# A copy ahead of another copy: the order of small vector and scalar work between attention items of a two-block transformer, one core

## The chip, the cores and the metric

The kernel runs on one core of one Trainium2 chip. The metric is the device time of one launch in microseconds (us), lower is better.

## The reference

Two transformer blocks run one after the other on 512 tokens of width 1024, all in fp32. The first has two layers, each with a dilated attention (three groups, dilations 1, 4 and 16) beside a latent attention (MLA) and one output projection. The second has two feed-forward parts around a mixer of a gated recurrence and a windowed attention. What matters here:

```python
def first_block(...):
    for layer in range(DEPTH):                      # DEPTH = 2
        h = rms_norm(x, norm_g[layer])
        p = h @ w_in[layer]
        c_q, c_kv, k_r, gate_a, dil_qkv, gate_b = jnp.split(p, split_points, axis=-1)
        a = mla_attention(c_q, c_kv, k_r, ...) * jax.nn.silu(gate_a)
        b = dilated_attention(dil_qkv, cos_d, sin_d) * jax.nn.silu(gate_b)
        x = x + jnp.concatenate([a, b], axis=-1) @ w_out[layer]

def banded_attention(q, k, v, half):                # once for each of the three groups
    s = jnp.einsum('nbqhd,nbkhd->nbhqk', qp, kw).astype(jnp.float32) * (Dh ** -0.5)
    s = jnp.where(valid[None, :, None], s, -jnp.inf)
    m = jnp.max(s, axis=-1, keepdims=True)
    e = jnp.exp(s - m)
    l = jnp.sum(e, axis=-1, keepdims=True)
    o = jnp.einsum('nbhqk,nbkhd->nbqhd', (e / l).astype(v.dtype), vw)
```

## The kernel before

Every large product is made of three fp32r matmuls (high part by high part, and the two products with one low part), so TensorE (PE) has most of the work. VectorE (DVE) and ScalarE (ACT) split the weights into high and low parts, and do the small work of the attentions. All order is written out by hand: each engine has a program of its own (`_(pe)`, `_(act)`, `_(dve)`), instructions of an engine run in the order in which they are written, and semaphores tie the engines together.

An attention is a list of *items*. An item is one block of 128 queries (`t` = 0 to 3) of a pair of heads (`b` = 0, 1). A dilated attention (`("dil", L, hh)`, four of them: two layers, two halves of the heads) has 8 items in two groups of four, a latent one (`("mla", L)`, two of them) has 16 items in four groups of four. The first item of a group has `first`, the last one `last`. Counted from the attention's first item, I call them item 0, item 1 and so on; item 4 of a dilated attention is the first of its second group.

For an item of a dilated attention the steps are:

- **scores** (PE, L1371): 16 small products into two PSUM banks, one for each head. `acc_ready` tells of each head.
- **minima** (DVE, `maxima`, L2606): `least` adds the mask, scales by a negative number and takes the least value, in two halves for each head, so four for an item. Each shows in the trace as a custom instruction and a read of the accumulator (into `NAT` for the first half, `RES` for the second). The second half of each head raises `nm_ready`.
- **exponentials** (ACT, `exp_of_item`, L1952 and L1955): two for each head, into `PR`; the second raises `p_ready` of that head.
- **turn** (PE, L1387): the exponentials are transposed into PSUM banks 4 and 5; `t_ready` tells of each head.
- **turned halves** (`turned(n)`): DVE copies bank 4 into `PT` (L2635), ACT copies bank 5 (L1973); they raise `pt_dve` and `pt_act`.
- **values** (PE, L1419): 16 products of `PT` with the values, into banks 6 and 7, where the four items of a group gather; raises `pv_done`.
- **result**, once for each group: DVE copies bank 6 (L2657) and ACT bank 7 (L1980) into `ARENA`, which frees the banks for the next group. The values of a group's first item wait for both copies (`results_taken`).

PE's order in a dilated attention, for n = 1, 2, ...: scores(n+1), values(n-1), turn(n). So at n = 4 it does scores(5), values(3), turn(4), and at n = 5 scores(6), values(4), turn(5); the values(4) are the first of the new group.

A latent item has one maximum for each head (`reduce_max`, L2617), one exponential for each (L1948), the same turned halves, and PE's order is scores(n+1), turn(n), values(n-1). Its result is a gated product on DVE (L2650, L2653), for which PE first transposes widened sums (L1400, `spread_sums`; DVE takes the reciprocal at L2641, ACT widens it at L2007). While its items run, DVE also does two further kinds of work: `stack_low` (L2706) builds low parts of later queries (behind the turned half of items 2, 3 and others up to 7: behind items 6 and 7 there is one each), and `lo_of_value` (L2664) makes the low part `CATM` of a group that is already done, for the output projection that comes behind the attention. The three places of `lo_of_value` within the loop are set by the tuple `(6, 13, 14)`.

Of the kernel before, what the change touches and what calls it, by code (L numbers as in the profile page):

```python
# [29 lines left out]
ACT = mybir.ActivationFunctionType  # L30
AX = mybir.AxisListType

P = 128
S = 512
D = 1024
NT = S // P
# [24 lines left out]
NEG = -1e30  # L61
# [299 lines left out]
def build_program(nc, a, out):  # L361

    pl = make_plan()
    ctx = ExitStack()
    with ctx:
# [169 lines left out]
        def bank(i, n=1):  # L535
            return PS[:, i * S:(i + n) * S]
# [51 lines left out]
        p_ready = sem("p_ready")  # L588
# [1244 lines left out]
        def _(act):  # L1833
# [100 lines left out]
            def ready(key):  # L1934
                act.wait_ge(acc_ready, pl.acc[key])

            def exp_of_item(n, heads=(0, 1)):
                it = pl.items[n]
                kind, t, j = it["kind"], it["t"], it["j"]
                for b in heads:  # L1940
                    act.wait_ge(nm_ready, 2 * n + 1 + b)
                    if n >= 2:
                        act.wait_ge(t_ready, 2 * n - 3 + b)
                    sc = bank(2 * pl.pair["item", n] + b)
                    pr = PR[:, n % 2, b * S:(b + 1) * S]
                    if kind == "mla":
                        h = 2 * j + b
                        last = nc.scalar.activation(pr, sc, ACT.Exp, bias=NMM[:, h, t:t + 1], scale=1.0,  # L1948
                                                    accum_out=LSM[:, h, t:t + 1])
                    elif kind == "dil":  # L1950
                        hh, h = it["hh"], 2 * it["jj"] + b
                        nc.scalar.activation(pr[:, 0:2 * P], sc[:, 0:2 * P], ACT.Exp,  # L1952
                                             bias=NAT[:, hh, 0, 0, t, h:h + 1], scale=-1.0,
                                             accum_out=NAT[:, hh, 1, 0, t, h:h + 1])
                        last = nc.scalar.activation(pr[:, 2 * P:], sc[:, 2 * P:], ACT.Exp,  # L1955
                                                    bias=RES[:, hh, t, 0, h:h + 1], scale=-1.0,
                                                    accum_out=RES[:, hh, t, 1, h:h + 1])
                    else:
                        w = min(t + 1, 2) * P
                        for u in range(2):  # L1960
                            h = 4 * j + 2 * u + b
                            last = nc.scalar.activation(pr[:, u * 2 * P:u * 2 * P + w], sc[:, u * 2 * P:u * 2 * P + w],
                                                        ACT.Exp, bias=SNM[:, h, t:t + 1], scale=-1.0,
                                                        accum_out=SLS[:, h, t:t + 1])
                    last.then_inc(p_ready, 1)
# [44 lines left out]
            def attention(name, filler):  # L2010
                n0, n1 = pl.item_at[name]
                mla = name[0] == "mla"
                if not mla:
                    table(ACT.Exp)
                exp_of_item(n0)
                exp_of_item(n0 + 1)
                filler()
                for n in range(n0, n1):
                    more = n0 + 1 < n + 1 < n1
                    if more:  # L2020
                        exp_of_item(n + 1, (0, 1) if mla else (0,))
                    turned(n)
                    if mla and pl.items[n]["last"]:
                        sums_wide(pl.items[n])
                    if n > n0 and pl.items[n - 1]["last"] and not mla:
                        result(pl.items[n - 1])
                    if more and not mla:
                        exp_of_item(n + 1, (1,))
                    if n > n0 + 1 and pl.items[n - 2]["last"] and mla:
                        hi_of_value(("mla", name[1], pl.items[n - 2]["j"]))  # L2030
                if mla:
                    hi_of_value(("mla", name[1], HEADS // 2 - 1))
                else:
                    result(pl.items[n1 - 1])
                act.wait_ge(w_hi, pl.chunk[filler_of[name]] + 3)
# [412 lines left out]
        def _(dve):  # L2448
# [35 lines left out]
            def ready(key):  # L2484
                dve.wait_ge(acc_ready, pl.acc[key])
# [118 lines left out]
            def least(sc, add, first, out_):  # L2604

                return nc.vector.tensor_tensor_reduce(out=sc, in0=sc, in1=add, scale=-HD_SCALE, scalar=first,  # L2606
                                                      op0=ALU.add, op1=ALU.min, accum_out=out_)

            def maxima(n):
                it = pl.items[n]  # L2610
                kind, t, j = it["kind"], it["t"], it["j"]
                for b in range(2):
                    ready(("item", n, b))
                    sc = bank(2 * pl.pair["item", n] + b)
                    if kind == "mla":
                        h = 2 * j + b
                        last = nc.vector.reduce_max(NMM[:, h, t:t + 1], sc, AX.X, negate=True)  # L2617
                    elif kind == "dil":
                        hh, h = it["hh"], 2 * it["jj"] + b
                        least(sc[:, 0:2 * P], MASK[:, t, :], -2 * NEG, NAT[:, hh, 0, 0, t, h:h + 1])  # L2620
                        last = least(sc[:, 2 * P:], MASK[:, NT, :], -2 * NEG, RES[:, hh, t, 0, h:h + 1])
                    else:
                        w = min(t + 1, 2) * P
                        for u in range(2):
                            h = 4 * j + 2 * u + b
                            last = least(sc[:, u * 2 * P:u * 2 * P + w], BIAS[:, h, 256 - w:256], NSK[:, h:h + 1],
                                         SNM[:, h, t:t + 1])
                    last.then_inc(nm_ready, 1)

            def turned(n):  # L2630
                it = pl.items[n]
                dve.wait_ge(t_ready, 2 * n + 2)
                if n >= 2:
                    dve.wait_ge(pv_done, n - 1)
                nc.vector.tensor_copy(used_half(it, PT[:, n % 2, 0:S]), used_half(it, bank(4))).then_inc(pt_dve, 1)  # L2635
# [7 lines left out]
            def result(it):  # L2643

                n, j = it["n"], it["j"]
                if it["kind"] == "mla":
                    g = NT * it["L"] + j
                    dve.wait_ge(rlt_ready, g + 1)
                    dve.wait_ge(gate_a_ready, it["L"] + 1)
                    tt(GA[:, j, :], GA[:, j, :], bank(7), ALU.mult).then_inc(gated_a, 1)  # L2650
                    dve.wait_ge(gated_a, g + 1)
                    dve.wait_ge(pv_done, n + 1)
                    tt(GA[:, j, :], GA[:, j, :], bank(6), ALU.mult).then_inc(o_dve, 1)  # L2653
                    return
                dve.wait_ge(pv_done, n + 1)
                dst = OUN[:, j, 0, :] if it["kind"] == "dil" else OSU[:, 2 * j, :]
                nc.vector.tensor_copy(dst, bank(6)).then_inc(o_dve, 1)  # L2657

            def lo_of_value(key):

                kind, L, j = key
                dve.wait_ge(cat_hi, pl.val[key])
                cat, src = (CATM, GA) if kind == "mla" else (CATD, GB)
                tt(cat[:, j, 1, :], src[:, j, :], cat[:, j, 0, :].bitcast(F32), ALU.subtract).then_inc(cat_lo, 1)  # L2664
# [45 lines left out]
            def attention(name, filler=None):  # L2710
                n0, n1 = pl.item_at[name]
                mla = name[0] == "mla"
                maxima(n0)
                maxima(n0 + 1)
                if filler:
                    filler()
                for n in range(n0, n1):
                    it = pl.items[n]
                    if n0 + 1 < n + 1 < n1:
                        maxima(n + 1)  # L2720
                    turned(n)
                    if mla and heads_to_stack(name, n):
                        stack_low(name, heads_to_stack(name, n))
                    if mla and it["last"]:
                        sums_spread(it)
                    if n > n0 and pl.items[n - 1]["last"]:
                        result(pl.items[n - 1])
                    if mla and n - n0 in (6, 13, 14):
                        lo_of_value(("mla", name[1], (6, 13, 14).index(n - n0)))
                result(pl.items[n1 - 1])  # L2730
                if mla:
                    lo_of_value(("mla", name[1], HEADS // 2 - 1))
                dve.wait_ge(w_split, pl.chunk[filler_of[name]] + 3)
# [679 lines left out]
```

## Time and profile before

| | |
|---|---|
| median of 3 runs | 2043.9 us (2043.89 to 2044.02) |
| the profiled execution: its time | 2043.58 us |
| its span in the profile | 2041.8 us |
| PE matmul busy | 2022.4 us, 99% of the span |
| DVE busy | 1323.6 us, 65% |
| ACT busy | 911.6 us, 45% |

The span is the stretch that the profiler sees; 1.8 us of the profiled execution lie around it. The profiled execution is 0.3 us under the median of the runs. Idle time of PE is what a change can win here; busy shares of DVE and ACT are averages over the whole kernel, and are much higher within an attention.

### The profile page before, as it was taken

The page shows a single profiled execution, that of the slowest core. Times are in us where ns is not written, and L with a number is a line of the kernel's source. Part 1 is how long each engine was busy: PE and PEld are TensorE (multiplying, and loading weights), DVE is VectorE, ACT ScalarE, POOL GpSimd, SP SyncE. Part 2 cuts the span into 40 slices and gives each one's busy share as a digit, 9 for nine tenths or more (in the row PEclk, how much of TensorE's full clock was granted, in tenths as well). Part 3 has the DMA queues.
Part 4 walks back from the last instruction along what each step waited for, and adds up shares of the span by engine and source line. Part 5 has one row for each costly group of instructions (what it writes and reads, how often), then busy time and mean ns, then how long its engine had stood idle before and what let it go on. Part 6 is the DMA issues. An engine that isn't in the chain of part 4 may idle for free.

```text
span 2041.8 us, 31282 instructions
## 1 busy us (share of the span) xinstructions
PE 2022.4 (99%) x13047; PEld 1720.3 (84%) x13047; DVE 1323.6 (65%) x1784; ACT 911.6 (45%) x1444; POOL 130.2 (6%) x127
## 2 busy tenths in 40 slices
PE   9999999999999999999999999999999999999998
PEld 7888878788888877789999888787788888999987
DVE  6456478845556577667898547786653437898633
ACT  5252245733151436545545437464632247545423
POOL 0110010400010101300000001001000001000001
PEclk9999999999999999999999999999999999999999
DMA  6332322123313311132332233334023323242321
GB/s 196 114 94 62 103 64 86 43 63 102 109 59 88 120 45 63 43 124 83 92 116 83 104 133 106 102 117 131 22 82 103 100 86 114 83 125 83 104 103 62
DMA packets 158832, 189.49 MB, mean 93 GB/s; under 512 B 4386, under 2 KB 148836, under 8 KB 158564
## 3 DMA queue, kind: packets, MB, share of 16 engines
q1 hardware_dynamic: 155092, 176.51, 27.4%
q0 software_dynamic: 3424, 10.90, 1.7%
q8 instruction: 104, 1.70, 0.4%
q14 instruction: 36, 0.29, 0.0%
q10 hardware_dynamic: 176, 0.07, 0.0%
HBM read 182.20 MB, written 7.36 MB: 93 GB/s over the span
## 4 chain that ended last, share of the span: by engine, by line
PE 95%; DVE 3%; ACT 1%; issue 1%; DMA 0%; DVEq 0%; SPq 0%; ACTq 0%
PE PS L1208 27%; PE PS L1210 26%; PE PS L1209 26%; PE PS L1419 4%; PE PS L1371 3%; PE PS L1387 2%; PE PS L1220 1%; PE PS L1216 1%; PE PS L1217 1%; DVE PT L2635 1%; PE PS L1315 1%; PE PS L1582 0%; PE PS L1656 0%; DVE QRS L2706 0%; PE PS L1344 0%
## 5 line engine op out<-in xcount | busy, mean ns | idle before, releaser
L1208 PE MATMUL PS<-UH,WH 128*128 128x512 f32 (+1 forms) x1472 | 533.8, 363 | 0.9 <-DVE UL L3067 0.9
L1210 PE MATMUL PS<-UH,WL 128*128 128x512 f32 (+1 forms) x1472 | 527.4, 358 | 0.0
L1209 PE MATMUL PS<-UL,WH 128*128 128x512 f32 (+1 forms) x1472 | 527.3, 358 | 0.0
L1861 ACT ACTIVATE WH<-WS 128x2048 fp32r<-128x2048 f32 x104 | 199.6, 1919 | 612.5 <-PE PS L1210 588.8
L2481 DVE TENSOR_TENSOR WL<-WS,WH 128x2048 fp32r<-128x2048 f32 x104 | 238.0, 2289 | 257.4 <-ACT WH L1861 257.3
L1208 PEld LDWEIGHTS PS<-UH,WH 128*128 128x128 f32 x1472 | 278.2, 189 | 47.2 <-issue 6.1
L1210 PEld LDWEIGHTS PS<-UH,WL 128*128 128x128 f32 x1472 | 278.2, 189 | 41.1
L1209 PEld LDWEIGHTS PS<-UL,WH 128*128 128x128 f32 x1472 | 278.4, 189 | 38.6
L1419 PE MATMUL PS<-PT,ARENA 128*64 128x128 f32 x1248 | 85.8, 279 | 7.6 <-DVE PT L2635 2.7
L1419 PEld LDWEIGHTS PS<-PT,ARENA 128*64 128x64 f32 x1248 | 67.0, 136 | 22.7 <-DVE PT L2635 13.6
L1208 PE MATMUL PS<-WH,UH 128*128 128x512 f32 (+1 forms) x224 | 84.0, 375 | 0.2 <-issue 0.2
L1209 PE MATMUL PS<-WL,UH 128*128 128x512 f32 (+1 forms) x224 | 83.8, 374 | 0.0
L1210 PE MATMUL PS<-WH,UL 128*128 128x512 f32 (+1 forms) x224 | 83.8, 374 | 0.0
L1208 PE MATMUL PS<-S12H,WH 128*128 128x256 f32 x288 | 81.5, 283 | 0.0
L1209 PE MATMUL PS<-S12L,WH 128*128 128x256 f32 x288 | 81.5, 283 | 0.0
L1210 PE MATMUL PS<-S12H,WL 128*128 128x256 f32 x288 | 81.5, 283 | 0.0
L1208 PE MATMUL PS<-S34Hf,WH 128*128 128x256 f32 x288 | 81.5, 283 | 0.0
L1209 PE MATMUL PS<-S34Lf,WH 128*128 128x256 f32 x288 | 81.5, 283 | 0.0
L1210 PE MATMUL PS<-S34Hf,WL 128*128 128x256 f32 x288 | 81.5, 283 | 0.0
L2088 ACT ACTIVATE WH<-RAW 128x1024 fp32r<-128x1024 f32 x60 | 63.2, 1055 | 37.2 <-PE PS L1210 37.2
L2814 DVE TENSOR_TENSOR WL<-RAW,WH 128x1024 fp32r<-128x1024 f32 x60 | 73.0, 1220 | 8.1 <-ACT WH L2088 8.1
L2635 DVE COPY PT<-PS 128x512 f32<-128x512 f32 (+1 forms) x80 | 53.9, 673 | 26.7 <-PE PS L1387 25.6
(393 smaller groups left out, 4070.9 us busy)
## 6 DMA issues: line engine op xcount, KB each, us to landing
WS<-in_w_in SPq DMA_DIRECT2D x50, 1024.0 KB, 5.3
WS<-in_ffn_w SPq DMA_DIRECT2D x46, 1024.0 KB, 5.3
RAW<-in_ffn_w SPq DMA_DIRECT2D x20, 1024.0 KB, 7.9
WS<-in_w_in SPq DMA_DIRECT2D x22, 512.0 KB, 4.4
WS<-in_w_out SPq DMA_DIRECT2D x8, 1024.0 KB, 5.1
WS<-in_w_gate SPq DMA_DIRECT2D x8, 1024.0 KB, 5.4
WS<-in_w_attn_out SPq DMA_DIRECT2D x4, 1024.0 KB, 5.1
WS<-in_w_lru_out SPq DMA_DIRECT2D x4, 1024.0 KB, 5.0
```

What stands on the lines that cost most here:

```text
L1208: nc.tensor.matmul(dst, sh, mh, start=start, stop=False, skip_group_check=True)
L1209: nc.tensor.matmul(dst, sh, ml, start=False, stop=False, skip_group_check=True)
L1210: return nc.tensor.matmul(dst, sl, mh, start=False, stop=stop, skip_group_check=True)
L1216: nc.tensor.matmul(dst, sh, mh, start=start, stop=False, skip_group_check=True)
L1371: last[b] = nc.tensor.matmul(acc[:, c0:c0 + w], q, k, start=start, stop=True, skip_group_check=True)
L1387: last = nc.tensor.transpose(turned_half(bank(4 + r), 4 * b + k), PR[rows_of(r), n % 2, b * S + k * P:b * S + (k + 1) * P], IDN[rows_of(r) ...
L1419: last = nc.tensor.matmul(dst, v, turned_block(n, k), start=start, stop=stop, skip_group_check=True)
L1861: nc.scalar.activation(WH[:, c % 2, 0:kt * n], staged(c, kt * n), ACT.Copy).then_inc(w_hi, 1)
L2088: nc.scalar.activation(group_slot(WH, f, g), group_source(i, j), ACT.Copy).then_inc(grp_hi, 1)
L2481: tt(WL[:, c % 2, 0:kt * n], staged(c, kt * n), WH[:, c % 2, 0:kt * n].bitcast(F32), ALU.subtract).then_inc(w_split, 1)
L2635: nc.vector.tensor_copy(used_half(it, PT[:, n % 2, 0:S]), used_half(it, bank(4))).then_inc(pt_dve, 1)
L2814: tt(group_slot(WL, f, g), group_source(i, j), group_slot(WH, f, g).bitcast(F32), ALU.subtract).then_inc(grp_lo, 1)
```

## The change

In each dilated attention, around item 4 alone (`n > n0` and `first`), both DVE and ACT get an order of their own. DVE does three of the four minima of item 5, then the result copy of the first group, then the turned half of item 4, and then the fourth minimum. ACT does one exponential of item 5, then the result copy, then the turned half, and then the other three exponentials. What is computed stays the same, and so does the number of instructions. Apart from this, in each latent attention the first `lo_of_value` moves from behind item 6 to behind item 9 (the tenth item).

```diff
@@ _(act)
+            def exp_of_half(n, b, u):
+                it = pl.items[n]
+                t, hh, h = it["t"], it["hh"], 2 * it["jj"] + b
+                if u == 0:
+                    act.wait_ge(nm_ready, 2 * n + 1 + b)
+                    if n >= 2:
+                        act.wait_ge(t_ready, 2 * n - 3 + b)
+                cols = slice(2 * P * u, 2 * P * u + 2 * P)
+                sc = bank(2 * pl.pair["item", n] + b)
+                pr = PR[:, n % 2, b * S:(b + 1) * S]
+                if u == 0:
+                    nc.scalar.activation(pr[:, cols], sc[:, cols], ACT.Exp, bias=NAT[:, hh, 0, 0, t, h:h + 1], scale=-1.0,
+                                         accum_out=NAT[:, hh, 1, 0, t, h:h + 1])
+                else:
+                    nc.scalar.activation(pr[:, cols], sc[:, cols], ACT.Exp, bias=RES[:, hh, t, 0, h:h + 1], scale=-1.0,
+                                         accum_out=RES[:, hh, t, 1, h:h + 1]).then_inc(p_ready, 1)
@@ attention of _(act)
                 for n in range(n0, n1):
                     more = n0 + 1 < n + 1 < n1
+                    if name[0] == "dil" and n > n0 and pl.items[n]["first"]:
+                        exp_of_half(n + 1, 0, 0)
+                        result(pl.items[n - 1])
+                        turned(n)
+                        exp_of_half(n + 1, 0, 1)
+                        exp_of_half(n + 1, 1, 0)
+                        exp_of_half(n + 1, 1, 1)
+                        continue
@@ _(dve)
+            def maxima_of_half(n, b, u):
...
+                if u == 0:
+                    ready(("item", n, b))
+                sc = bank(2 * pl.pair["item", n] + b)
+                if u == 0:
+                    least(sc[:, 0:2 * P], MASK[:, t, :], -2 * NEG, NAT[:, hh, 0, 0, t, h:h + 1])
+                else:
+                    least(sc[:, 2 * P:], MASK[:, NT, :], -2 * NEG, RES[:, hh, t, 0, h:h + 1]).then_inc(nm_ready, 1)
@@ attention of _(dve)
+                    if name[0] == "dil" and n > n0 and it["first"]:
+                        maxima_of_half(n + 1, 0, 0)
+                        maxima_of_half(n + 1, 0, 1)
+                        maxima_of_half(n + 1, 1, 0)
+                        result(pl.items[n - 1])
+                        turned(n)
+                        maxima_of_half(n + 1, 1, 1)
+                        continue
...
-                    if mla and n - n0 in (6, 13, 14):
-                        lo_of_value(("mla", name[1], (6, 13, 14).index(n - n0)))
+                    if mla and n - n0 in (9, 13, 14):
+                        lo_of_value(("mla", name[1], (9, 13, 14).index(n - n0)))
```

The program's order on DVE around item 4 of the first dilated attention, before (each pair of ISA rows is one minimum, the COPY into `PT` is the turned half, the COPY into `ARENA` is the result):

```order
L2606 ISA PS,NAT<-PS,MASK 128x256
L2606 ISA NAT 128x1
L2606 ISA PS,RES<-PS,MASK 128x256
L2606 ISA RES 128x1
L2606 ISA PS,NAT<-PS,MASK 128x256
L2606 ISA NAT 128x1
L2606 ISA PS,RES<-PS,MASK 128x256
L2606 ISA RES 128x1
L2635 COPY PT<-PS 128x512
L2657 COPY ARENA<-PS 128x512
```

The same place of the changed kernel (its line numbers are higher by the lines that were added):

```order
L2632 ISA PS,NAT<-PS,MASK 128x256
L2632 ISA NAT 128x1
L2632 ISA PS,RES<-PS,MASK 128x256
L2632 ISA RES 128x1
L2632 ISA PS,NAT<-PS,MASK 128x256
L2632 ISA NAT 128x1
L2695 COPY ARENA<-PS 128x512
L2673 COPY PT<-PS 128x512
L2632 ISA PS,RES<-PS,MASK 128x256
L2632 ISA RES 128x1
```

The result copy has moved ahead of the turned half, and the fourth minimum from ahead of both to behind both. On ACT the same place before (the rows into `PR` are exponentials, `PT` the turned half, `ARENA` the result):

```order
L1952 ACTIVATE PR,NAT<-PS,NAT 128x256
L1955 ACTIVATE PR,RES<-PS,RES 128x256
L1973 ACTIVATE PT<-PS 128x512
L1980 ACTIVATE ARENA<-PS 128x512
L1952 ACTIVATE PR,NAT<-PS,NAT 128x256
L1955 ACTIVATE PR,RES<-PS,RES 128x256
```

And of the changed kernel (L1949 and L1952 are here the new helper's exponentials, L1998 is the result, L1991 the turned half):

```order
L1949 ACTIVATE PR,NAT<-PS,NAT 128x256
L1998 ACTIVATE ARENA<-PS 128x512
L1991 ACTIVATE PT<-PS 128x512
L1952 ACTIVATE PR,RES<-PS,RES 128x256
L1949 ACTIVATE PR,NAT<-PS,NAT 128x256
L1952 ACTIVATE PR,RES<-PS,RES 128x256
```

One exponential changes places with the result copy; the turned half keeps its place in the count. On DVE in the first latent attention, from behind the turned half of item 6 on, before:

```order
L2706 SCALAR_TENSOR_TENSOR QRS<-TMP,QRH 32x512
L2664 TENSOR_TENSOR CATM<-ARENA,CATM 128x512
L2617 TENSOR_REDUCE NMM<-PS 128x1 x2
L2635 COPY PT<-PS 128x512
L2706 SCALAR_TENSOR_TENSOR QRS<-TMP,QRH 32x512
L2641 RECIPROCAL RLM<-LSM 128x8
L2617 TENSOR_REDUCE NMM<-PS 128x1 x2
L2635 COPY PT<-PS 128x512
```

And of the changed kernel, on to the place where the low part now stands:

```order
L2744 SCALAR_TENSOR_TENSOR QRS<-TMP,QRH 32x512
L2655 TENSOR_REDUCE NMM<-PS 128x1 x2
L2673 COPY PT<-PS 128x512
L2744 SCALAR_TENSOR_TENSOR QRS<-TMP,QRH 32x512
L2679 RECIPROCAL RLM<-LSM 128x8
L2655 TENSOR_REDUCE NMM<-PS 128x1 x2
L2673 COPY PT<-PS 128x512
L2688 TENSOR_TENSOR ARENA<-ARENA,PS 128x512
L2691 TENSOR_TENSOR ARENA<-ARENA,PS 128x512
L2655 TENSOR_REDUCE NMM<-PS 128x1 x2
L2673 COPY PT<-PS 128x512
L2702 TENSOR_TENSOR CATM<-ARENA,CATM 128x512
```

The write of `CATM` has left the place ahead of item 8's maxima, and stands behind the turned half of item 9. PE's order is the same in both kernels, and so are those of the DMA queues and of GpSimd.

## Rows read from the trace of the kernel before

**Rows 1.** The page's first line.

```profile
span 2041.8 us, 31282 instructions
```

**Rows 2.** Waits of PE over the whole span: in total, times, longest, all us.

```profile
PE PS L1419 <- DVE ARENA L2657: 2.6, 4, 0.6
...
PE PS L1387 <- issue: 0.8, 2, 0.4
```

**Rows 3.** Timeline of PE, first dilated attention: start us, us, what, idle before.

```profile
143.71 1.09 PE L1419 MATMUL PS<-PT,ARENA 128*64 128x128 f32 x16
...
146.33 1.09 PE L1419 MATMUL PS<-PT,ARENA 128*64 128x128 f32 x16
...
149.66 1.09 PE L1419 MATMUL PS<-PT,ARENA 128*64 128x128 f32 x16 [0.64 <-DVE ARENA L2657]
150.68 0.71 PE L1387 MATMUL PS<-IDN,PR 64*128 64x64 f32 x16
...
152.27 1.09 PE L1419 MATMUL PS<-PT,ARENA 128*64 128x128 f32 x16
```

**Rows 4.** Timeline of DVE, the same stretch.

```profile
147.17 0.14 DVE L2606 DVE_READ_ACCUMULATOR2_ANT RES<- 128x1 f32 x1
...
147.55 0.14 DVE L2606 DVE_READ_ACCUMULATOR2_ANT NAT<- 128x1 f32 x1
...
147.94 0.14 DVE L2606 DVE_READ_ACCUMULATOR2_ANT RES<- 128x1 f32 x1
148.11 0.69 DVE L2635 COPY PT<-PS 128x512 f32<-128x512 f32 x1
148.72 0.68 DVE L2657 COPY ARENA<-PS 128x512 f32<-128x512 f32 x1
149.32 0.42 DVE L2606 CUSTOM_DVE_ANT_0 PS<-PS,MASK 128x256 f32<-128x256 f32 x1
149.66 0.14 DVE L2606 DVE_READ_ACCUMULATOR2_ANT NAT<- 128x1 f32 x1
```

**Rows 5.** Timeline of ACT, the same stretch.

```profile
142.98 0.59 ACT L1973 ACTIVATE PT<-PS 128x512 f32<-128x512 f32 x1
...
147.35 0.47 ACT L1952 ACTIVATE PR<-PS,NAT 128x256 f32<-128x256 f32 x1 [0.26 <-DVE RES L2606]
...
148.26 0.60 ACT L1973 ACTIVATE PT<-PS 128x512 f32<-128x512 f32 x1
148.74 0.60 ACT L1980 ACTIVATE ARENA<-PS 128x512 f32<-128x512 f32 x1
...
151.44 0.60 ACT L1973 ACTIVATE PT<-PS 128x512 f32<-128x512 f32 x1 [0.20 <-PE PS L1387]
```

**Rows 6.** Timeline of PE, first latent attention.

```profile
372.81 0.73 PE L1371 MATMUL PS<-KRS,QRS 64*128 64x512 f32 x4
...
375.54 1.09 PE L1419 MATMUL PS<-PT,ARENA 128*64 128x128 f32 x16
...
385.37 0.74 PE L1371 MATMUL PS<-KRS,QRS 64*128 64x512 f32 x4
...
387.22 0.71 PE L1387 MATMUL PS<-IDN,PR 64*128 64x64 f32 x16 [0.41 <-issue]
...
388.61 1.09 PE L1419 MATMUL PS<-PT,ARENA 128*64 128x128 f32 x16
```

**Rows 7.** Timeline of DVE, first latent attention.

```profile
383.56 0.99 DVE L2664 TENSOR_TENSOR CATM<-ARENA,CATM 128x512 fp32r<-128x512 f32 x1
384.48 1.28 DVE L2617 TENSOR_REDUCE NMM<-PS 128x1 f32<-128x512 f32 x2
...
392.31 0.68 DVE L2635 COPY PT<-PS 128x512 f32<-128x512 f32 x1
393.99 1.29 DVE L2617 TENSOR_REDUCE NMM<-PS 128x1 f32<-128x512 f32 x2 [1.00 <-PE PS L1371]
```

**Rows 8.** Timeline of ACT, first latent attention.

```profile
386.53 0.59 ACT L1973 ACTIVATE PT<-PS 128x512 f32<-128x512 f32 x1
```

More of the change, by code:

```diff
@@ L2607, in least @@
                                                       op0=ALU.add, op1=ALU.min, accum_out=out_)
+            def maxima_of_half(n, b, u):
+                it = pl.items[n]
+                t, hh, h = it["t"], it["hh"], 2 * it["jj"] + b
+                if u == 0:
[5 more added lines that the diff above has]
+                    least(sc[:, 2 * P:], MASK[:, NT, :], -2 * NEG, RES[:, hh, t, 0, h:h + 1]).then_inc(nm_ready, 1)
             def maxima(n):
```

## The prediction

> **What bounds the kernel now.** I read the page's head first. The span is 2041.8 us [rows 1], and TensorE's matmuls fill 99% of it, so the kernel ends when PE's queue ends and only PE's idle time can be won. The next view is the list of what PE waited for over the whole span. Two of its entries lie where the change works: the values of a group's first item waiting for DVE's result copy, four times, 2.6 us together, and a turn that starts late, twice, 0.8 us together [rows 2]. That is 3.4 us in all, 0.17% of the time, and it caps what the change can win, but for small waits that the list doesn't carry. Then I read the timelines of PE, DVE and ACT side by side around one place of each kind. The other places of a kind repeat it: each of the four dilated attentions shows the same 0.6 us, and each of the two latent ones the same 0.4 us.
>
> In the first dilated attention PE runs in a rhythm: from values(4) to values(5) it takes 152.27 - 149.66 = 2.61 us [rows 3]. From values(3) at 146.33 the next values are due at 148.94; they start at 149.66, 0.72 us late, of which the trace calls 0.64 idle. The reason stands on DVE: the turned half at 148.11, and only then the result copy at 148.72, behind four minima [rows 4]. Values follow a DVE result copy by 149.66 - 148.72 = 0.94 us. ACT did its own result copy at 148.74 [rows 5], which is shorter, and so isn't the last one here. Behind item 4 there is slack again: ACT stood idle 0.20 us ahead of its turned half at 151.44 [rows 5], which started when turn(5), at 150.68, was 0.76 us old [rows 3].
>
> In the latent attention the late one is turn(8) at 387.22, with 0.41 us idle ahead of it, for which no releaser is named [rows 6]. Its code waits for ACT's turned half of item 7, and that starts at 386.53 and lasts 0.59, so it ends at 387.12, 0.10 us before the turn [rows 8]. That copy stands behind both exponentials of item 8, these wait for DVE's maxima at 384.48, and these stand right behind the low part `CATM`, which starts at 383.56 and takes 0.99 us [rows 7]. So the low part is the root of this wait.
>
> **The change, dilated part (four places).** Nothing is removed or added, and no DMA is moved. I lay the new order along the measured distances.
>
> DVE: the third minimum's accumulator read is at 147.55. A copy follows the last read by 148.11 - 147.94 = 0.17 [rows 4], so the result copy starts at 147.72. It needs values(3), which started at 146.33 and last 1.09, so they end at 147.42 [rows 3]: 0.30 us of room. A copy takes 148.72 - 148.11 = 0.61 of the engine, so the turned half starts at 148.33, 0.22 later than before. The fourth minimum follows 0.60 later at 148.93, its read 0.34 after that, at 149.27 [rows 4].
>
> PE: values(4) now wait for the turned half. With the same 0.94 as for the result copy they start at 149.27, 0.39 us earlier than before, 0.33 later than their rhythm. Turn(5) follows 1.02 later [rows 3], at 150.29.
>
> ACT: an exponential occupies (148.26 - 147.35) / 2 = 0.455 and a copy 148.74 - 148.26 = 0.48 [rows 5]. From 147.35: result copy at 147.80, turned half at 148.28, second exponential of head 0 at 148.76. The third could start at 149.21, but it needs the fourth minimum, since head 1's flag is raised only there. An exponential followed the accumulator read by 147.35 - 147.17 = 0.18 [rows 4, 5], so it starts at 149.27 + 0.18 = 149.45: **a new wait of 0.24 us on ACT**. Queued behind it are the fourth exponential (149.90), the two of item 6's head 0 (150.36 and 150.81), and then the turned half of item 5, at 151.27. Turn(5) alone would allow 150.29 + 0.76 = 151.05. So ACT is now what is late next, and values(5) wait for it: they followed ACT's copy at 142.98 by 143.71 - 142.98 = 0.73 [rows 3, 5], which gives 152.00 instead of 152.27. Of the 0.72 us at values(4), 0.27 is kept at values(5), and the rest is given back by ACT. After that there is room again: item 6's head 1 is done about 1.5 us behind the copy at 151.27, thus before turn(6) at 152.00 + 1.02 = 153.02. Four places give 4 x 0.27 = 1.1 us.
>
> Bounds for this term. Above: if the fourth minimum comes in time, values(5) are bound by turn(5) and start at 151.05 + 0.73 = 151.78, a gain of 0.49 for each place, 2.0 in all. Below: if ACT's instructions take 0.07 us more each over the four that follow the new wait, nothing is left; the 0.27 is a difference of long chains, and each link is known to some 0.03. I take 0.27, because every link of it has a row.
>
> On exponentials there is a rule in the Trainium skill, ScalarE: Activation LUTs, section Rules for kernel authors: about 0.3 us for each ACTIVATE and 0.83 ns for each element. For 256 elements that is an estimate of 0.51 us. The trace's 0.455 between starts disagrees. By the rule's figure in the four exponentials alone (4 x 0.055 = 0.22 later) the place would give 0.05 us instead of 0.27, and the change 1.2 us in all.
>
> **The change, latent part (two places).** Without the low part, DVE is free for item 8's maxima as soon as the scores are there. The same attention has this very place without a low part one group earlier: there the stretch from scores(5) to values(3), with a turn and the transposed sums in between, takes 375.54 - 372.81 = 2.73 us; from scores(9) to values(7) it takes 388.61 - 385.37 = 3.24 [rows 6]. The earlier place has `stack_low` work on DVE just as this one does. So the gain is 0.51 for each attention, 1.0 for two. At its new place the low part stands behind the turned half that starts at 392.31 and ahead of maxima at 393.99, with 1.00 us of idle between them [rows 7]. Even at 0.99 us it fits, and everything there moves with PE, so I cost it at nothing. If that cover were gone, it would cost at most what it costs now, 0.51, and the gain here would be nil. Its reader, the output projection, comes behind the attention.
>
> **Sum.** 1.1 + 1.0 = 2.1 us. The profiled execution took 2043.6 (a span of 2041.8 and 1.8 around it), which becomes 2041.5; the median of the runs is 0.3 above that execution, so I forecast **2041.8 us**. PE waits for no weight and for no DMA behind these places, so what it gains here nobody takes back.
>
> **The rivals.**
>
> - *ACT eats all of the dilated gain.* The four instructions behind the new wait, or the wait itself, are a little longer than I laid them, and values(5) start where they did. For it: the room is only 0.27 us, and ACT is filled from 147.35 to 151.27 without a pause but for the new one. Against it: the rows are steady. Time: 2043.9 - 1.0 = 2042.9, chance 0.15. The skill's figure for an ACTIVATE, cited above, leads close to here.
> - *The fourth minimum is no wait.* DVE runs its fourth minimum early enough, and the gain is bounded by turn(5): 2.0 + 1.0 = 3.0, or 2040.9. For it: DVE's turned half doesn't have to wait for anything. Against it: the sum above, 0.24 us short. Chance 0.09.
> - *The change doesn't do what it says in the latent part*: the low part at item 9 pushes the maxima behind it, or the late turn has another cause. Time 2043.9 - 1.1 = 2042.8. Against it: the matching place without a low part. Chance 0.04.
> - *Slower: the result copies wait in front of the turned halves.* Both copies need values(3) finished, and now the turned half and three exponentials are queued behind them. The room is 0.30 us on DVE and 147.80 - 147.42 = 0.38 on ACT. If the flag of values(3) comes d us later than these starts, the whole chain of both engines moves by d. It eats the dilated gain at d = 0.27, and the kernel is slower than before from d = 0.27 + 1.0 / 4 = 0.52 on; at d = 0.8 the time would be 2043.9 + 4 x 0.53 - 1.0 = 2045.0. Chance 0.03.
>
> **How the numbers follow.** The forecast as laid out has the remaining 0.69, with a range of its own of 2041.2 to 2042.4 (0.15 us more or less at each dilated place). The range of 2040.7 to 2043.1 takes in the second case's 2040.9 and the first's 2042.9 and leaves about 1 in 10 outside. A measurement of this kernel can tell about 0.2% (4 us) from no change, and all cases but the extreme ends of the last lie within it. Faster by more than that would need more than the 3.4 us of idle time in the list, 0.02; slower by more would need d = 0.27 + (1.0 + 4.1) / 4 = 1.5 us, 0.02; the rest, 0.96, is no change that can be told.
>
> **What the new profile would show.** PE's wait for the result copy in the four dilated attentions gone, and values(4) with some 0.3 us of idle that is ended by DVE's or ACT's turned half. On ACT a short idle time, about 0.2 us, between the second and third exponential of item 5, ended by DVE's minimum. At values(5) a new idle time of about 0.1 us ended by ACT's turned half, and a distance from values(3) to values(5) of 5.67 us where it was 5.94. In the latent attentions no idle time ahead of turn(8), and 2.7 us from scores(9) to values(7). I am wrong if ACT's turned half of item 5 starts at its old distance from values(3), if PE waits for the result copies as before, or if new waits stand at item 9 or 10 of the latent attentions.

## The result: 0.16% slower, and the profile after

| | before | changed |
|---|---|---|
| median | 2044.45 us (17 runs, 2043.72 to 2045.41) | 2047.03 us (17 runs, 2045.80 to 2051.73) |
| ratio | | 1.0016, 95% interval 1.0009 to 1.0023 |
| span of the profiled execution | 2041.8 us | 2044.2 us |

The change was forecast to win 2.1 us and cost 2.6, by the medians. (The ratio in the table isn't that of the medians, which is 1.0013: the mean times are 3.2 us apart.) Its runs also spread: from the fastest to the slowest it is 5.9 us, where before it was 1.7. The list of PE's waits in the changed kernel begins:

```profile
PE PS L1387 <- ACT PT L1991: 4.6, 2, 2.5
PE PS L1419 <- DVE PT L2673: 2.7, 8, 0.4
PE PS L1419 <- ACT ARENA L1998: 1.8, 3, 0.6
```

Both waits of [rows 2] are gone; the second and third line stood in the list of the kernel before too. At the top stands a new wait: a turn that waits for ACT's turned half, twice, 4.6 us together (2.49 in the first latent attention and 2.16 in the second). PE's order is the same in both kernels, so I could subtract the starts of every group of its matmuls in the two traces. The shift moves at these places alone (us, + is later; the changed kernel entered the first attention 0.3 us later, through its input loads):

| place | step | times | sum |
|---|---|---|---|
| dilated, values(4) | -0.67 | 4 | -2.7 |
| dilated, scores(7) and values(5) | +0.23 | 4 | +0.9 |
| latent, turn(8) | -0.50 and -0.52 | 2 | -1.0 |
| latent, turn(11) | +2.66 and +2.32 | 2 | +5.0 |

**The dilated part** does what was laid out. PE, DVE and ACT in the first dilated attention of the changed kernel (start us, us, what):

```profile
146.63 1.09 PE L1419 MATMUL PS<-PT,ARENA 128*64 128x128 f32 x16
...
149.28 1.09 PE L1419 MATMUL PS<-PT,ARENA 128*64 128x128 f32 x16
150.30 0.80 PE L1387 MATMUL PS<-IDN,PR 64*128 64x64 f32 x16
...
152.12 1.09 PE L1419 MATMUL PS<-PT,ARENA 128*64 128x128 f32 x16
```

```profile
147.85 0.14 DVE L2632 DVE_READ_ACCUMULATOR2_ANT NAT<- 128x1 f32 x1
147.85 0.68 DVE L2695 COPY ARENA<-PS 128x512 f32<-128x512 f32 x1
148.45 0.68 DVE L2673 COPY PT<-PS 128x512 f32<-128x512 f32 x1
149.05 0.42 DVE L2632 CUSTOM_DVE_ANT_0 PS<-PS,MASK 128x256 f32<-128x256 f32 x1
149.39 0.14 DVE L2632 DVE_READ_ACCUMULATOR2_ANT RES<- 128x1 f32 x1
```

```profile
147.64 0.47 ACT L1949 ACTIVATE PR<-PS,NAT 128x256 f32<-128x256 f32 x1 [0.24 <-DVE RES L2632]
148.10 0.59 ACT L1998 ACTIVATE ARENA<-PS 128x512 f32<-128x512 f32 x1
148.58 0.60 ACT L1991 ACTIVATE PT<-PS 128x512 f32<-128x512 f32 x1
149.06 0.48 ACT L1952 ACTIVATE PR<-PS,RES 128x256 f32<-128x256 f32 x1
149.56 0.47 ACT L1949 ACTIVATE PR<-PS,NAT 128x256 f32<-128x256 f32 x1
...
151.37 0.61 ACT L1991 ACTIVATE PT<-PS 128x512 f32<-128x512 f32 x1
```

From values(3) to values(5) it is 152.12 - 146.63 = 5.49 us, against 152.27 - 146.33 = 5.94 before [rows 3]: 0.45 won at this place, and values(4) start without idle time. The result copy starts with the third read, not 0.17 behind it, the fourth minimum is ready that much sooner, and ACT's third exponential starts at 149.56 where it could have started at about 149.51.

**The latent part** holds the loss. DVE, GpSimd, ACT and PE around items 8 to 11 of the first latent attention in the changed kernel, with PE's late turn of the second one as the last line:

```profile
388.81 0.69 DVE L2691 TENSOR_TENSOR ARENA<-ARENA,PS 128x512 f32<-128x512 f32 x1
...
391.27 0.68 DVE L2673 COPY PT<-PS 128x512 f32<-128x512 f32 x1
391.87 3.89 DVE L2702 TENSOR_TENSOR CATM<-ARENA,CATM 128x512 fp32r<-128x512 f32 x1
395.68 1.28 DVE L2655 TENSOR_REDUCE NMM<-PS 128x1 f32<-128x512 f32 x2
```

```profile
388.67 1.89 POOL L1096 CAST WH<-WS 128x2048 fp32r<-128x2048 f32 x1 [5.18 <-DVE PT L2673]
390.64 4.57 POOL L1099 TENSOR_TENSOR WL<-WS,WH 128x2048 fp32r<-128x2048 f32 x1
395.16 2.35 POOL L1096 CAST WH<-WS 128x2048 fp32r<-128x2048 f32 x1
397.59 4.55 POOL L1099 TENSOR_TENSOR WL<-WS,WH 128x2048 fp32r<-128x2048 f32 x1
```

```profile
396.39 0.69 ACT L1966 ACTIVATE PR<-PS,NMM 128x512 f32<-128x512 f32 x1 [3.14 <-DVE NMM L2655]
...
397.74 0.59 ACT L1991 ACTIVATE PT<-PS 128x512 f32<-128x512 f32 x1
```

```profile
398.43 0.71 PE L1387 MATMUL PS<-IDN,PR 64*128 64x64 f32 x16 [2.49 <-ACT PT L1991]
...
401.96 0.66 PE L1400 MATMUL PS<-IDN,ARENA 128*128 128x128 f32 x4
...
841.60 0.71 PE L1387 MATMUL PS<-IDN,PR 64*128 64x64 f32 x16 [2.16 <-ACT PT L1991]
```

The low part took 3.89 us (3.55 in the second latent attention), not 0.7 or 0.99. The page counts this as busy time of DVE; only the duration gives it away. GpSimd, which has a row of its own in this stretch, was subtracting weights from 390.64 to 395.21, and DVE's instruction ended at 395.76, 0.55 behind that. Then the chain that the prediction knew from item 8 ran at item 11: maxima late, exponentials late, turned half late, turn late. Where GpSimd's cast had taken 1.89 us, the one that began in the last 0.6 us of DVE's instruction took 2.35. But DVE's other work beside GpSimd isn't slow: the copy at 391.27, which reads PSUM alone, takes its usual 0.68, and the product at 388.81, with one input in PSUM and one in SBUF, takes 0.69 beside GpSimd's cast.

### The profile page after: what moved, and what is told of

It reads as the page before. It is cut to its first block, busy times and chain, and to the rows that moved or that the text cites. A ratio compares the mean times of both kernels' runs of the same rounds, so it can differ in the third digit from the quotient of the medians.

```text
span 2044.2 us, 31282 instructions
## 1 busy us (share of the span) xinstructions
PE 2022.8 (99%) x13047; PEld 1721.0 (84%) x13047; DVE 1328.7 (65%) x1784; ACT 911.4 (45%) x1444; POOL 131.2 (6%) x127
## 4 chain that ended last, share of the span: by engine, by line
PE 94%; DVE 3%; issue 1%; ACT 1%; DMA 0%; DVEq 0%; SPq 0%; ACTq 0%
PE PS L1208 27%; PE PS L1210 26%; PE PS L1209 26%; PE PS L1419 3%; PE PS L1371 3%; PE PS L1387 2%; PE PS L1220 1%; PE PS L1216 1%; PE PS L1217 1%; PE PS L1315 1%; DVE PT L2673 0%; PE PS L1582 0%; PE PS L1656 0%; DVE NMM L2655 0%; PE PS L1344 0%
```

## The experiments

My theory then: a DVE instruction with both inputs in SBUF (the low part reads `ARENA` and `CATM`) cannot run while GpSimd runs an instruction that reads SBUF; it waits for the end of that one instruction. The rivals: the write is slow for another reason (ScalarE writes another part of `CATM` from 392.61 on, while it runs), it runs at a fraction of its speed, or the dilated part has a hand in the loss.

All medians, in us. The runs were made in three sets, each with the kernel before beside them on the same chip: dil_only, latent_only, pool_later and low_at_10 (before: 2044.22), then fill_gap, pool_pieces, low_at_11 and four_minima (2043.94), then fill_gap_10 and low_at_10_again (2044.11). Differences to before are within a set. Two intervals reach 1: those of four_minima and fill_gap_10.

| run | median, lowest, highest (runs) | ratio to before, interval | low part, its longest |
|---|---|---|---|
| dil_only | 2042.42, 2041.82, 2042.74 (11) | 0.9990, 0.9981 to 0.9999 | 1.00 |
| latent_only | 2049.89, 2047.71, 2051.31 (8) | 1.0026, 1.0016 to 1.0036 | 3.92 |
| pool_later | 2041.80, 2041.18, 2042.90 (11) | 0.9988, 0.9979 to 0.9997 | 1.81, and 0.68 at item 9 |
| low_at_10 | 2041.14, 2040.56, 2041.82 (10) | 0.9985, 0.9976 to 0.9994 | 1.02 |
| fill_gap | 2056.81, 2056.37, 2057.19 (5) | 1.0061, 1.0049 to 1.0074 | 3.91 |
| pool_pieces | 2041.43, 2040.88, 2042.58 (11) | 0.9986, 0.9978 to 0.9995 | 1.50, and 0.68 in the first attention |
| low_at_11 | 2047.94, 2046.25, 2051.64 (10) | 1.0019, 1.0010 to 1.0028 | 4.34 |
| four_minima | 2042.49, 2042.22, 2042.91 (11) | 0.9992, 0.9983 to 1.0001 | 0.99 |
| fill_gap_10 | 2045.83, 2045.60, 2047.60 (11) | 1.0009, 1.0000 to 1.0018 | 3.89 |
| low_at_10_again | 2041.06, 2040.71, 2042.29 (11) | 0.9986, 0.9977 to 0.9995 | 1.02 |

### Each part alone

`dil_only` is the changed kernel with the old tuple, `latent_only` the kernel before with the new one:

```diff
-                    if mla and n - n0 in (9, 13, 14):
-                        lo_of_value(("mla", name[1], (9, 13, 14).index(n - n0)))
+                    if mla and n - n0 in (6, 13, 14):
+                        lo_of_value(("mla", name[1], (6, 13, 14).index(n - n0)))
```

> The dilated part alone, low part back behind item 6. My theory: the dilated part wins 0.44 us at each of four places, as the changed kernel's timeline shows, and the loss is all in the latent attentions; so 1.8 us faster than before, ratio 0.9991, and little spread between runs. Rival: the dilated part costs something elsewhere, and the time stays at or above before.

> The low part behind item 9 alone, dilated part as before. My theory: VectorE's write of CATM waits until GpSimd's subtraction ends (about 3.9 us instead of 0.7), PE stands about 2.5 us before the turn of item 11 in each latent attention and wins 0.5 at item 8: 3.8 us slower than before at the least, with a spread of several us upwards. If the spread comes with a lower granted clock behind the two gaps, the slower runs of the changed kernel are explained too. Rival (the dilated part causes the loss or the spread): within 1 us of before, little spread.

The dilated part alone is 1.8 us faster, by its median, and its runs spread by 0.9 us. The latent part alone is 5.7 us slower and spreads by 3.6. So the loss and the spread both belong to the move of one instruction. The two medians don't add up to the changed kernel's (5.7 - 1.8 = 3.9, and it lost 2.6). The starts of PE's groups do: without the clock, the latent places cost 4.0 us in either trace. The rest fits the clock, which the expectation named, and the profiled execution of `latent_only` shows such a loss. Windows of that trace (us, then busy us of PE, PEld, DVE, ACT, GpSimd, then the granted clock, the DMA share and GB/s), and PE's timeline:

```profile
396.00:400.00 4.00, 1.58 (x14) 0.87 (x10) 4.00 (x6) 1.93 (x6) 3.92 (x3) 1.00 0.45 156
400.00:402.00 2.00, 1.90 (x32) 1.64 (x32) 1.23 (x3) 2.00 (x7) 2.00 (x1) 0.84 0.60 212
402.00:404.00 2.00, 2.00 (x12) 1.50 (x12) 0.00 (x0) 0.34 (x1) 1.80 (x1) 0.50 0.03 8
404.00:406.00 2.00, 2.00 (x28) 1.56 (x26) 1.35 (x3) 0.62 (x2) 0.00 (x0) 0.81 0.41 138
406.00:408.00 2.00, 2.00 (x26) 1.61 (x24) 1.81 (x3) 1.31 (x5) 0.00 (x0) 1.00 1.02 357
```

```profile
400.10 0.72 PE L1387 MATMUL PS<-IDN,PR 64*128 64x64 f32 x16 [2.52 <-ACT PT L1973]
...
402.11 1.22 PE L1371 MATMUL PS<-KRS,QRS 64*128 64x512 f32 x4
...
405.15 0.66 PE L1400 MATMUL PS<-IDN,ARENA 128*128 128x128 f32 x4
```

Behind the 2.52 us in which PE stood, the granted clock fell to 0.50, the lower of its two levels (1.2 instead of 2.4 GHz), and was back at 1.00 from 406 on. From the turn to the transposed sums PE took 405.15 - 400.10 = 5.05 us; the profiled execution of the changed kernel, in which the clock held, took 401.96 - 398.43 = 3.53 for the same work. So this fall cost 1.5 us, on top of the gap itself.

### The overlap with GpSimd taken away

`pool_later` keeps the low part behind item 9 and lets GpSimd begin one item later:

```diff
                 if name[0] == "mla":
-                    pool.wait_ge(pt_dve, pl.item_at[name][0] + 9)
+                    pool.wait_ge(pt_dve, pl.item_at[name][0] + 10)
```

> The changed kernel, but GpSimd starts its weight split in the latent attentions one item later, behind the turned half of item 9 and so about when the low part starts. Theory (VectorE's two-SBUF-input subtraction and GpSimd's subtraction exclude each other): the low part takes 0.7 us again, no wait of PE at item 11, and the time is 2.8 us below before (1.8 dilated, 1.0 latent), ratio 0.9986. Rival (the write is slow because ScalarE writes the same tensor CATM beside it, or because of its place): it still takes about 3.9 us and the time stays above before.

The low part, at the same place of the program, takes 0.68 us again (DVE, then GpSimd, in the first latent attention):

```profile
392.98 0.68 DVE L2702 TENSOR_TENSOR CATM<-ARENA,CATM 128x512 fp32r<-128x512 f32 x1
...
405.36 1.81 DVE L2702 TENSOR_TENSOR CATM<-ARENA,CATM 128x512 fp32r<-128x512 f32 x1
```

```profile
393.55 1.89 POOL L1096 CAST WH<-WS 128x2048 fp32r<-128x2048 f32 x1 [8.91 <-DVE PT L2673]
395.52 4.59 POOL L1099 TENSOR_TENSOR WL<-WS,WH 128x2048 fp32r<-128x2048 f32 x1
...
402.03 4.59 POOL L1099 TENSOR_TENSOR WL<-WS,WH 128x2048 fp32r<-128x2048 f32 x1
```

So the place doesn't make it slow. Nor does ScalarE: its write of `CATM` starts 0.74 us behind the start of the low part in both kernels, when an instruction of 0.68 is over. The kernel came out 2.4 us below before, 0.4 short of what I expected, and the trace says why: GpSimd's second subtraction now runs until 406.62 and catches the *next* low part, behind item 13, which ends at 407.17, again 0.55 behind it. Values behind that place come 0.3 us later in each latent attention.

### How long it waits

`low_at_10` and `low_at_11` change the tuple's 9 into 10 and 11. `pool_pieces` cuts GpSimd's subtraction:

```diff
-                    nc.gpsimd.tensor_tensor(WL[:, c % 2, :], WS[:, c % 2, :], WH[:, c % 2, :].bitcast(F32),
-                                            ALU.subtract).then_inc(w_split, 1)
+                    for i in range(4 if name[0] == "mla" else 1):
+                        part = slice(512 * i, 512 * (i + 1)) if name[0] == "mla" else slice(0, 2048)
+                        ins = nc.gpsimd.tensor_tensor(WL[:, c % 2, part], WS[:, c % 2, part],
+                                                      WH[:, c % 2, part].bitcast(F32), ALU.subtract)
+                    ins.then_inc(w_split, 1)
```

> The changed kernel with the low part behind item 10 instead of 9. Theory (it waits for the end of whatever GpSimd runs): it starts some 0.5 us before the end of GpSimd's first subtraction and takes 1.1 to 1.3 us, nearly all of it within VectorE's idle time; about 2.7 us below before. Rival (a fixed price for running beside GpSimd, or slow for another reason): 3.9 us again, or a slowdown in proportion to the overlap, then at most 0.9 us.

> The changed kernel with the low part behind item 11, where it starts about 0.8 us into GpSimd's second subtraction (or, if it comes sooner, within the copy ahead of it). Theory: if the subtraction is under way it takes until that ends and 0.55 us more, about 4.3 us, and PE waits at item 13, up to 3 us in each latent attention, 2048 or more; if only the copy is under way, 0.7 to 1.5 us and 2041. Rival (it is the place behind item 9 that is slow): 0.7 us, 2041.5.

> The changed kernel, but in the latent attentions GpSimd subtracts in four pieces of 512 columns (about 1.15 us each) instead of one instruction of 4.6 us. Theory (VectorE waits for the end of the one GpSimd instruction that is under way, no longer): the low part takes between 0.7 and 1.9 us, PE waits at item 11 for nothing or up to 0.5 us, and the time is about 2.5 us below before. Rival (it waits until GpSimd has nothing more to do, or runs at a fraction of its speed beside it): 3.9 us again and no gain over the changed kernel.

`low_at_10`, GpSimd and then DVE:

```profile
390.31 4.58 POOL L1099 TENSOR_TENSOR WL<-WS,WH 128x2048 fp32r<-128x2048 f32 x1
394.84 2.36 POOL L1096 CAST WH<-WS 128x2048 fp32r<-128x2048 f32 x1
```

```profile
394.43 1.02 DVE L2702 TENSOR_TENSOR CATM<-ARENA,CATM 128x512 fp32r<-128x512 f32 x1
395.62 1.29 DVE L2655 TENSOR_REDUCE NMM<-PS 128x1 f32<-128x512 f32 x2 [0.18 <-PE PS L1371]
```

`low_at_11`, the same two engines:

```profile
398.41 4.56 POOL L1099 TENSOR_TENSOR WL<-WS,WH 128x2048 fp32r<-128x2048 f32 x1
```

```profile
399.18 4.34 DVE L2702 TENSOR_TENSOR CATM<-ARENA,CATM 128x512 fp32r<-128x512 f32 x1
```

The end of the low part less the end of GpSimd's subtraction is the same each time: 395.45 - 394.89 = 0.56 behind item 10, 403.52 - 402.97 = 0.55 behind item 11, 395.76 - 395.21 = 0.55 behind item 9, 0.55 in `pool_later`. It doesn't matter whether the two overlap by 0.5 us or by 3.8. That is waiting for an end, not running at a share of the speed. With pieces of 512 columns DVE comes in between two of them. In the first latent attention of `pool_pieces` the low part starts just as a piece ends and takes 0.68 us. In the second it starts within a piece (GpSimd, then DVE):

```profile
832.00 1.28 POOL L1101 TENSOR_TENSOR WL<-WS,WH 128x512 fp32r<-128x512 f32 x1
```

```profile
832.34 1.50 DVE L2705 TENSOR_TENSOR CATM<-ARENA,CATM 128x512 fp32r<-128x512 f32 x1
```

It ends at 833.84, 0.56 behind the end of that one piece at 833.28, with two more pieces to come. The kernel is 2.5 us below before, although nothing has moved out of the way. The rule that bears on this is in the Trainium skill, SBUF — State Buffer, section Who interferes with whom: a VectorE instruction with two SBUF inputs contends with a GpSimd instruction that reads SBUF, and whichever comes first holds the shared port for its whole instruction. The traces agree, with 3.9 and 4.3 us for an instruction of 0.7.

`low_at_10` came out a little better than expected on both counts, 1.02 us for the low part and 3.1 us below before; in the second latent attention the low part starts only 0.1 us ahead of the subtraction's end and takes 0.68.

`low_at_11` behaved as its first case: PE waits 2.46 and 2.15 us at the turn of item 13 in the two latent attentions, and the runs spread by 5.4 us. Its profiled execution is the slowest of its ten, and there the granted clock was at the lower level behind both gaps (windows as above):

```profile
406.00:412.00 6.00, 5.81 (x54) 4.79 (x56) 3.35 (x6) 2.55 (x7) 0.00 (x0) 0.50 0.23 81
...
853.00:856.00 3.00, 3.00 (x22) 2.47 (x22) 1.94 (x4) 2.46 (x6) 0.00 (x0) 0.50 0.07 25
```

From turn(13) to values(13) of the first attention it took 412.43 - 406.19 = 6.24 us, against 408.44 - 404.84 = 3.60 in the changed kernel: this fall cost 2.6 us.

### The spread

`fill_gap` puts idle matmuls in front of the late turn, so that PE works through the wait; `fill_gap_10` has 10 in place of 34:

```diff
+                    if not ahead and n - n0 == 11:
+                        pe.wait_ge(gated_a, 4 * name[1] + 2)
+                        idle_products(34, bank(7)[:, 0:P])
                     turn(n)
```

> The changed kernel with 34 idle matmuls on PE (about 2.3 us, into a PSUM bank that is free then) between the scores of item 12 and the turn of item 11 of each latent attention, so that PE works while it waits. Theory (the runs of the changed kernel that are 1 to 6 us above its fastest lose that time to a lower granted clock behind the two gaps): the low part still takes 3.9 us, the time stays at the fastest of the changed kernel, about 2045.9, and the spread of several us upwards is gone. Rival (the spread comes from VectorE and GpSimd taking turns in another way in some executions): the spread stays as it was.

> As the run with 34 idle matmuls, which outlasted the wait by 5.2 us in each latent attention, but with 10, which should last the 2.3 us that were meant. Theory (granted clock): 2045.9 to 2046.3 and a spread under 1.5 us, where the changed kernel has 6. Rival (VectorE and GpSimd take turns in another way in some executions): the median near 2047 and a spread as before.

I had mis-sized the first: 34 idle products last 7.9 us, not 2.3, so it outlasted the wait by 403.65 - 398.43 = 5.2 us in the first attention, and by the difference of PE's starts its time is 10.7 us too high for that reason alone. Its five runs lie within 0.8 us all the same. The second is sized to the gap. PE's timeline of `fill_gap_10`:

```profile
396.39 2.50 PE L1322 MATMUL PS<-ONES,IDN 128*128 128x128 f32 x20
398.96 0.71 PE L1387 MATMUL PS<-IDN,PR 64*128 64x64 f32 x16
```

Its median is 2045.83, 1.7 us above before where the changed kernel is 2.6 above, with more work for PE and the same 3.9 us in DVE. Nine of its eleven runs lie within 1.1 us, the highest 2.0 above the lowest. That is more than the 1.5 us that I expected, but the kernel before spreads by 1.7 itself, and the mean granted clock of the two highest is 1.000. So most of the changed kernel's spread is the clock behind the gap, and a part of its median: 0.9 us against this run, but only 0.4 against the 2.2 us that the shifts of PE's starts add up to, so the size isn't firm.

The mean granted clock of each execution, which was taken with its time, says the same. The nine runs of the changed kernel up to 2047.03 us have 0.999 or 1.000. The eight from 2047.06 us on have 0.998 or 0.997, and the three slowest of them (2049.99, 2051.70 and 2051.73) 0.997. Against 0.999 or 1.000, a mean of 0.997 over 2047 us is a loss of some 4 to 6 us, an estimate from these figures. Why the clock falls in one execution and holds in another the runs don't show: the gaps are the same 2.5 and 2.2 us in the profile where it held and in the two where it fell.

### Which part of the dilated change wins

`four_minima` is the dilated part alone, with DVE's fourth minimum back in front of both copies:

```diff
                         maxima_of_half(n + 1, 1, 0)
+                        maxima_of_half(n + 1, 1, 1)
                         result(pl.items[n - 1])
                         turned(n)
-                        maxima_of_half(n + 1, 1, 1)
```

> The dilated part alone with VectorE's fourth minimum back ahead of both copies (still result copy first), low part behind item 6, ScalarE as in the change. Theory: the values of item 4 start 0.3 us later than with the change, but ScalarE no longer waits for the minimum, so the values of item 5 are only some 0.1 us later; gain 0.35 us at each place, time 1.4 us below before. Rival (the moved minimum is what wins): gain 0.1 us or less at each place, time as before.

It is 1.5 us below before, where `dil_only` is 1.8; its interval reaches 1, so the size rests on the traces. In PE's starts the two differ by 0.30 us at values(4), and 0.2 of it comes back by values(5). So where the fourth minimum stands is worth 0.1 us a place, and the rest of the win is the order of the copies, on DVE and on ACT together: what each engine's new order is worth alone was not run.

### The best version

> The changed kernel with the low part behind item 10, once more with more rounds, as the best version that the experiments point to: 2.7 us below before (1.8 from the dilated attentions, 1.0 from the latent ones), with no wait of PE behind item 9. If the first measurement was luck, it comes out at the 1.8 us of the dilated part alone.

`low_at_10` is 3.1 us below the kernel before in the first set and again in the third, 0.15% and 0.14%, with intervals clear of 1 both times. Against the kernel before, that is 5.6 to 5.7 us better than the changed kernel. (In the difference of PE's starts it is 2.7 to 2.8 us, the 2.7 that was expected.) It is what the change was meant to be: 1.8 us from the dilated attentions, and 1.0 from the latent ones at a place where the low part's 1.02 us end 0.2 us before DVE's next maxima can start.

## Why the prediction was wrong

- **What bounds the kernel, and the two causes.** Right. The four waits for DVE's result copy and the two late turns went away as described, the latter by 0.50 and 0.52 us where I had 0.51.
- **The dilated term**, 4 x 0.27 = 1.1 us. Right in mechanism and too small: it measured 0.44 a place in the difference of the starts, 1.8 in all, and 1.8 in `dil_only`. That is just outside the 0.15 us more or less that I allowed for a place, and within the upper bound of 0.49. The link that was mis-sized is the 0.17 us between the last read and a copy. In the kernel before, the copy at 148.11 was not waiting for DVE but for turn(4), which starts at 147.36 there: 0.75 behind it, as the copy behind turn(5) with its 0.76. In the changed kernel the result copy starts with the read. ACT's new wait, laid at 0.24 us, is 0.05 for the same reason, and values(5) start 0.18 earlier than laid (152.12, against 152.00 and the 0.30 by which this trace is later from values(3) on). So the case that I gave 0.09, the fourth minimum no wait, was nearer than the one laid out, and the case that ACT eats the gain, at 0.15, did not happen. A smaller slip moved no number: against the 0.51 us for one whole exponential I held 0.455, which is a distance between starts; an exponential lasts 0.47 [rows 5].
- **The latent term's new place**: this step failed. "Even at 0.99 us it fits, and everything there moves with PE, so I cost it at nothing." It took 3.89 and 3.55 us, and PE waited 2.49 and 2.16 us: 5.0 us in the starts of turn(11), where the sum has nothing. I had named this as a rival (the low part pushes the maxima behind it), with a chance of 0.04, and bounded it at what it cost before, 0.51 us for each attention. Both came from looking at DVE, ACT and PE alone. The sign stood in [rows 7], in the 0.99 us of the low part: the same instruction needs 0.68 to 0.69 us at its other places. I carried this 0.3 us over as a property of the instruction, and it was a wait for the engine whose timeline I hadn't opened. At the old place GpSimd ran short casts, four in 2.97 us, and the low part began in the last of them; at the new place it runs a 4.6 us subtraction. The rows of the kernel before that I didn't look up (GpSimd's four casts, the last of them by itself, then DVE):

```profile
381.05 2.97 POOL L1145 CAST QRS<-QRH 32x512 fp32r<-32x512 f32 x4 [9.65 <-PE PS L1371]
383.06 0.96 POOL L1145 CAST QRS<-QRH 32x512 fp32r<-32x512 f32 x1
```

```profile
382.83 0.70 DVE L2706 SCALAR_TENSOR_TENSOR QRS<-TMP,QRH 32x512 fp32r<-32x512 f32 x1
...
405.29 0.68 DVE L2664 TENSOR_TENSOR CATM<-ARENA,CATM 128x512 fp32r<-128x512 f32 x1
```

These casts end at 384.02, and the low part of [rows 7] at 384.55, 0.53 behind them, nearly the distance of the experiments. The last cast took 0.96 us where the other three take 0.6 each: it had met the `stack_low` instruction at 382.83, which has two SBUF inputs too.

- **"What it gains here nobody takes back."** The clock did, in part: behind a wait of 2.5 us on PE it fell in some executions, and cost 1.5 us more in one trace and 2.6 in another.
- **The slower rival** (result copies waiting for values) did not happen.

## What to carry to other kernels

Before an instruction moves on VectorE, count its SBUF inputs, and if there are two, open GpSimd's timeline at the new place (an instruction with one was not slowed here): it may have to wait for the end of whatever GpSimd is running, and the slack has to hold that instruction's length. A duration above that of the instruction's peers can be a wait that the profile books as busy; find out whose before you reuse the number. Where such work must overlap, several short GpSimd instructions let VectorE in between, and one long one doesn't. And when a kernel's runs spread, compare the mean granted clock of its executions before anything else.

## What the runs showed of the hardware

- A VectorE subtraction with two SBUF inputs (128x512 fp32, 0.68 us alone) ended 0.55 to 0.56 us after the end of the GpSimd subtraction beside it, in four traces with overlaps from 0.5 to 3.8 us. GpSimd's cast behind it took 2.35 instead of 1.89 us. With GpSimd's subtraction in four pieces, it ended 0.56 us behind the one piece that was under way.
- A VectorE copy that reads PSUM alone (0.68 us) and a product of one PSUM and one SBUF input (0.69 us) were not slowed by a GpSimd instruction beside them.
- After a gap of 2.2 to 2.5 us on PE the granted clock fell to the lower level (0.50) in some executions and held in others with the same gaps; where it fell, PE lost 1.5 us in `latent_only` and 2.6 in the first attention of `low_at_11`. With ten idle products in the gap the loss against the kernel before went from 2.6 to 1.7 us by the medians, and the spread from 5.9 to 2.0.
